# Weight look-ahead, buffers, broadcast rows and residual of a hybrid layer moved around the end of token mixing

### What is the reference?

```python
mix = _merge(fourier, ol_h, gate_pre, w_four_proj, w_hgrn_proj, w_out, b_out)   # y @ w_o + b_o
xl = _layernorm(ALPHA * xl + mod[2] * mix, ln_post_g[0], ln_post_b[0])
hl2 = _modulate(xl, mod[3], mod[4])
xl = _layernorm(ALPHA * xl + mod[5] * _mlp(hl2, w1, b1, w2, b2), ln_post_g[1], ln_post_b[1])
```

### Which lines change?

- Splits run three units ahead from `hgrn` 0 on and four ahead in the MLP; before, two.
- The four extra `raw` and `high` buffers come into use at `hgrn` 0, not at `out` 0 (`deep`). `hgrn` 0 and 1 now load into `more2` and `more3`, which are free after `mix`; `hgrn` 2, `out` 0, `out` 1 and `hgrn` 3 take the buffers of `four` 0 to 3, `out` 2 that of the last strip, `out` 3 and 4 the other two of `more`, and `out` 5 to 7 those of `hgrn` 0 to 2.
- The low part of `out` 2's unit and of `mlp1` 0's unit is taken on VectorE; before, on GpSimd.
- All five `first_rows` are requested at `mix`, after ScalarE's square. The other seven rows are requested one each at `mlp1` 0 to 6.
- The five parts of the first residual run at `hgrn` 0, 1, 2, `out` 0 and `out` 1, at the end of VectorE's work of the step; those of the second at `mlp1` 12 to 16.

```diff
+LOOK_MIX, LOOK_MLP = 3, 4
+PART_AT = {("hgrn", 0): 0, ("hgrn", 1): 1, ("hgrn", 2): 2, ("out", 0): 3, ("out", 1): 4}
...
-PARTS, PART0 = 5, 3
+PARTS, PART0 = 5, 12
...
-        step("out", k, take=[w("wo", k, "gpsimd" if k in (1, 2, 4) else "vector")])
+        step("out", k, take=[w("wo", k, "gpsimd" if k in (1, 4) else "vector")])
...
-        step("mlp1", n, take=[w("w1", n, "gpsimd" if n < 3 else "vector")])
+        step("mlp1", n, take=[w("w1", n, "gpsimd" if n in (1, 2) else "vector")])
...
-        deep = min(u for kind, a, take in plan for u in take if kind == "out")
+        deep = min(u for kind, a, take in plan for u in take if kind == "hgrn")
+        mlp = min(u for kind, a, take in plan for u in take if kind == "mlp1")
...
-            while upto < len(units) and self.ring[upto] <= seen + LOOK and all(
+            while upto < len(units) and self.ring[upto] <= seen + (
+                    LOOK_MLP if upto >= mlp else LOOK_MIX if upto >= deep else LOOK) and all(
...
-            second_rows = ((5, d["g1"]), (6, d["b1p"]), (7, res[1]))
+            second_rows = ((5, d["g1"]), (6, d["b1p"]), (7, res[1]), (0, d["b_ada"][5 * D:6 * D]), (1, d["b_mlp2"]), (2, d["g2"]), (4, d["b2p"]))
...
                     nc.scalar.activation(osq[:], oT[:], ACT.Square).then_inc(s["sq_s"], 1)
+                    for m, src in first_rows:
+                        load_rows(m, src, s["ld_rows"])
...
-                    if a[0] >= 1:
-                        load_rows(*first_rows[a[0] - 1], s["ld_rows"])
...
-                    if n < 2:
-                        load_rows(*first_rows[n + 3], s["ld_rows"])
-                    if n == 2:
-                        act.wait_ge(s["o_lo"], 1)
-                    if n >= 2:
-                        load_rows(*second_rows[n - 2], s["ld_rows2"])
-                elif kind == "out" and a[0] == 2:
-                    load_rows(*second_rows[2], s["ld_rows2"])
...
-                    act.wait_ge(s["z1n"], 2)
-                    for m, src in ((0, d["b_ada"][5 * D:6 * D]), (1, d["b_mlp2"]), (2, d["g2"]), (4, d["b2p"])):
-                        load_rows(m, src, s["ld_rows3"])
                 elif kind == "mlp1":
                     hidden(a[0], u)
+                    if a[0] == 0:
+                        act.wait_ge(s["o_lo"], 1)
+                        act.wait_ge(s["z1n"], 2)
+                    if a[0] < 7:
+                        load_rows(*second_rows[a[0]], s["ld_rows2"])
...
-                elif kind == "out" and 0 <= a[0] - 2 < PARTS:
-                    if a[0] == 2:
-                        dve.wait_ge(s["ld_rows"], 5 * 16)
-                    residual(a[0] - 2, xt, rows[0], rows[1], rows[3], rows[4], rows[2])
...
-                        dve.wait_ge(s["ld_rows2"], 3 * 16)
-                        dve.wait_ge(s["ld_rows3"], 4 * 16)
+                        dve.wait_ge(s["ld_rows2"], 7 * 16)
...
+                if (kind, a[0] if a else None) in PART_AT:
+                    part = PART_AT[kind, a[0]]
+                    if part == 0:
+                        dve.wait_ge(s["ld_rows"], 5 * 16)
+                    residual(part, xt, rows[0], rows[1], rows[3], rows[4], rows[2])
```

More of the change, by code:

```diff
@@ L362, in build_program @@
         o_s o_hi o_lo fo_ev y_s y_hi y_lo mv1_s std1_s nmr1_s z1a z1n t2_mm t2_ev t2_odd rows_mm h_hi h_lo m1_ev m1_sq g_hi g_lo mv2_s
-        std2_s nmr2_s zn0 z2n st_out ld_small ld_prow ld_posc ld_ctx ld_xin ld_bv ld_mask ld_rows ld_rows2 ld_rows3 vstep cons okeys_s cols_s sil0 st_x1""".split()
+        std2_s nmr2_s zn0 z2n st_out ld_small ld_prow ld_posc ld_ctx ld_xin ld_bv ld_mask ld_rows ld_rows2 vstep cons okeys_s cols_s sil0 st_x1""".split()
     s = {n: sem(n) for n in names}
@@ L1649, in _ @@
             pool.wait_ge(s["zn0"], 1)
-            pool.wait_ge(s["ld_rows3"], 4 * 16)
+            pool.wait_ge(s["ld_rows2"], 7 * 16)
             nc.gpsimd.tensor_tensor(z[:, 0, :], z[:, 0, :], rows[2][:], ALU.mult).then_inc(s["zn0"], 1)
```

### What did one profiled run look like?

How to read it: one execution, slowest core, us unless ns; L and a number is a source line. 1 busy time by engine, 2 the same in 40 slices (tenths; PEclk the granted TensorE clock), 3 DMA queues, 4 the chain that set the end, 5 groups by cost and what they waited for, 6 DMA issues and landing times. The chain is left out here.

```text
span 797.2 us, 11292 instructions; the slowest of 8 cores (783.5 to 797.2 us)
## 1 busy us (share of the span) xinstructions
PE 724.9 (91%) x4520; PEld 635.1 (80%) x4520; DVE 512.6 (64%) x677; ACT 373.2 (47%) x557; POOL 251.7 (32%) x153
## 2 busy tenths in 40 slices
PE   5839999999999999999899889998759999999994
PEld 2218888878889799889799889898548999999983
DVE  4978684375276686589778698645784753443446
ACT  1775566633244444344316254343416656555551
POOL 4651104421111311230215246425513433233332
PEclk9999999999999999999899899999988999999997
DMA  8979573657146458436124234339926555555511
GB/s 257 330 245 291 212 230 106 211 178 244 54 159 215 155 160 257 158 114 224 67 80 138 93 120 130 130 86 230 364 112 213 185 185 187 187 188 189 192 37 53
DMA packets 37827, 138.77 MB, mean 174 GB/s; under 512 B 4176, under 2 KB 4176, under 8 KB 37488
## 3 DMA queue, kind: packets, MB, share of 16 engines
q1 hardware_dynamic: 31392, 114.65, 44.8%
q0 software_dynamic: 4560, 16.79, 6.1%
q10 hardware_dynamic: 1824, 6.62, 2.6%
HBM read 129.65 MB, written 8.40 MB: 173 GB/s over the span
## 5 line engine op out<-in xcount | busy, mean ns | idle before, releaser
L458 PE MATMUL bank<-xs,low 128*128 128x256 f32 (+1 forms) x624 | 184.6, 296 | 0.0
L456 PE MATMUL bank<-xs,high 128*128 128x256 f32 (+1 forms) x592 | 178.9, 302 | 2.5 <-DVE low L1112 2.5
L457 PE MATMUL bank<-xs,high 128*128 128x256 f32 (+1 forms) x592 | 175.6, 297 | 0.0
L1112 DVE TENSOR_TENSOR low<-raw,high 128x1024 fp32r<-128x1024 f32 x75 | 107.2, 1432 | 87.1 <-ACT high L846 85.5
L846 ACT CAST high<-raw 128x1024 fp32r<-128x1024 f32 x105 | 109.6, 1047 | 43.0 <-PE bank L458 22.0
L458 PEld LDWEIGHTS bank<-xs,low 128*128 128x128 f32 x624 | 120.7, 193 | 2.5
L456 PEld LDWEIGHTS bank<-xs,high 128*128 128x128 f32 x592 | 114.8, 194 | 6.7 <-DVE low L1112 3.3
L1588 POOL TENSOR_TENSOR low<-raw,high 128x1024 fp32r<-128x1024 f32 x30 | 80.2, 2680 | 124.3 <-ACT high L846 124.2
L457 PEld LDWEIGHTS bank<-xs,high 128*128 128x128 f32 x592 | 114.6, 194 | 3.2 <-issue 0.2
L1592 POOL TENSOR_TENSOR xs<-xf,xs 128x1024 fp32r<-128x1024 f32 x18 | 46.9, 2603 | 174.8 <-ACT xs L873 174.8
L1592 POOL TENSOR_TENSOR gl<-mr,gh 128x256 fp32r<-128x256 f32 x32 | 24.8, 774 | 103.3 <-ACT gh L916 103.3
(11 more groups left out here) (266 smaller groups left out, 1657.9 us busy)
## 6 DMA issues: line engine op xcount, KB each, us to landing
raw<-in_w_ada SPq DMA_DIRECT2D x48, 512.0 KB, 5.7
raw<-in_w SPq DMA_DIRECT2D x35, 512.0 KB, 3.5
more<-in_w SPq DMA_DIRECT2D x29, 512.0 KB, 3.6
raw<-in_w_later SPq DMA_DIRECT2D x20, 512.0 KB, 5.9
xt<-in_x SPq DMA_DIRECT2D x16, 512.0 KB, 16.5
raw<-in_wg SPq DMA_DIRECT2D x16, 512.0 KB, 3.5
scratch_xn<-xt POOLq DMA_DIRECT2D x14, 512.0 KB, 6.5
xin<-scratch_xn POOLq DMA_DIRECT2D x7, 1024.0 KB, 6.4
```

Of the source, the lines that this page charges most:

```text
L456: nc.tensor.matmul(out, w[0], x[0], start=first, stop=False)
L457: nc.tensor.matmul(out, w[0], x[1], start=False, stop=False)
L458: return nc.tensor.matmul(out, w[1], x[0], start=False, stop=last)
L1112: nc.vector.tensor_tensor(lo, raw[ring.slot[u]][:], hi.bitcast(F32), ALU.subtract).then_inc(s["low_vector"], 1)
```

### How fast was the old version?

| what | value |
|---|---|
| median of three runs | 798.26 us (lowest 795.39) |
| the profiled execution | 799.24 us, of it a span of 797.2 us on its slowest core, core 2 |
| spans of the cores 0 to 7 | 793.6, 783.5, 797.2, 785.2, 788.3, 792.7, 786.2, 794.7 us |
| TensorE busy | 724.9 us (91% of the span) |
| VectorE, ScalarE, GpSimd busy | 512.6 (64%), 373.2 (47%), 251.7 us (32%) |
| DMA moved | 138.77 MB, mean 174 GB/s |

### What happened to the run time?

Change in run time: -0.95%.

The changed kernel takes **788.81 us** (median of four runs, 788.46 to 789.59), the kernel before 795.39, 795.84 and 798.26 beside it: a ratio of 0.9905, 95% interval 0.9879 to 0.9931. That is 1% faster and, by 2%, no change that counts. 788 us with a range of 779 to 797 was predicted. The profiled execution took 789.04 us, its span 786.9 us on its slowest core, core 0 (before: 799.24 and 797.2 on core 2). One execution of the kernel before took 872.22 us, and in some of the experiments two or more cores have a lower granted clock than the rest (0.945 against 0.98 on one chip), so ratios and times leave these out, and stages are compared on the other, undisturbed cores.

The account below looks back on a forecast made before the run. Late weights, then VectorE, were taken to bound the `out` stage, with TensorE full in the MLP. Gains of 8.0 + 0.5 + 2.2 = 10.7 us from 799.24 gave 788.5, taken as 788 (60%), range 779 to 797.

Parts of the forecast that it names:

- low parts done: first matmul of `out` 7: `out` stage: the row at 583.03, taken as the last group's start, comes 8.0 us earlier, with ends 7.0 and 16.0.
- the rest of the group: Last group of `out`: a clock that stays whole saves 0.5 us, between 0 and 2.4.
- MLP: MLP: TensorE has no gap there, so the look-ahead and row requests gain 0 us.
- end: End of the MLP: last unit's split ready before, `gl` late next; 2.2 us gained, between 1.4 and 3.2.
- Row requests at `mix`: At `mix`: five requests hold ScalarE's queue 2.0 us, covered by TensorE's work; cost nothing, without cover 2 us.
- `hgrn` 0 and 1 against the five rows: After `mix`: these weights land by 542.4 at worst, `hgrn` 0 starts at 541.6; nothing taken, other end 2 us lost.
- Weights of `out` timely: `out` stage: `w_out` units stop being late, landing within some 10 us, where they took 15.1.
- the pair VectorE and GpSimd next: `out` stage: their SBUF operations add up and are late next; TensorE waits 1 to 2.5 us at four places.
- The full sum of 31.3: First gate at 544.70 to last group: VectorE's and GpSimd's work without overlap, 31.3 us, ending at 576.0; 575 taken.
- TensorE stays the limit: Rival, `out` stage: VectorE and GpSimd interleave with far less loss; 19.7 us gained, 779 us; chance 21%.
- Weights as late as before: Rival, `out` stage: DMA rate, not row traffic, is the limit, landings stay near 15 us; 794 us; chance 12%.
- The lower clock through the stage: Rival, `out` stage: repeated short waits keep TensorE at the lower clock, group ends 4.9 us later; 803 us; chance 7%.

Follow-up runs that it names:

- e5: Changed kernel with two of the five first rows requested before `mix`, the rest at `square`, `four` 0 and 1: 784.44 us, ratio 0.9841.
- e10: e5 with splits two units ahead, not three, up to `out` 7: 789.55 us, ratio 0.9895.
- e12: e5 plus e4's low parts, two residual operations at `mix`, and splits three ahead only from `out` 0 on: 781.67 and 782.15 us.
- e4: Changed kernel with the low parts of `out` 1 and 4 on VectorE, not GpSimd: 788.12 and 788.16 us.
- e1: Changed kernel with the first residual's five parts back at `out` 2 to 6: undisturbed runs 793.64 to 795.87 us.
- e7: Changed kernel with the extra buffers and the look-ahead of three only from `out` 0 on: 788.97 us, one run.
- e8: Changed kernel with the seven later row requests back at their old places: 788.51 us, one run.
- e2: Changed kernel with splits two ahead in the MLP, not four: no total; the end takes 20.7 to 22.4 us against 19.4 to 19.7.

### Why was the prediction right in its total and where steps failed?

In absolute times of the two profiled executions:

| term | predicted | measured |
|---|---|---|
| low parts done: first matmul of `out` 7 | 8.0 | 583.03 - 577.88 = 5.2 |
| the rest of the group | 0.5 | 9.21 - 6.71 = 2.5 |
| MLP | 0 | 0.1 |
| end | 2.2 | 22.3 - 19.7 = 2.6 |
| sum | 10.7 | 799.24 - 789.04 = 10.2 (the spans differ by 10.3) |

**The row at 583.03 was misread as the group's start.** The group takes `out` 5, 6 and 7 in turn for each bank. VectorE's low parts of the three start at 569.57, 575.13 and 581.75 in the kernel before, so 583.03 is the first matmul of `out` 7, the third unit. The prediction's sum holds the low parts of all three, so it fits that row, and its partner afterwards is the one at 577.88. TensorE before, then after:

```profile
576.01 0.39 PE L456 MATMUL bank<-high,yh 128*128 128x512 f32 x1
...
578.48 0.50 PE L456 MATMUL bank<-more_high,yh 128*128 128x512 f32 x1 [1.62 <-DVE more_low L1112]
```

```profile
575.61 0.50 PE L460 MATMUL bank<-more_high,yh 128*128 128x512 f32 x1
...
576.75 0.50 PE L460 MATMUL bank<-more_high,yh 128*128 128x512 f32 x1 [0.17 <-DVE more_low L1110]
...
577.88 0.50 PE L460 MATMUL bank<-high,yh 128*128 128x512 f32 x1 [0.18 <-DVE low L1110]
```

The group itself starts only 0.4 us earlier (576.01 and 575.61); what went are the waits inside it. Even the row of `out` 7 came 5.2 us earlier and not the 7 to 10 that were to show the forecast right, because of what comes next.

**Row requests at `mix`, costed at nothing: this step failed.** The prediction took five requests at 0.40 us, 2.0 in all, with TensorE and two strips as cover, and gave the first gate of `hgrn` 0 its old time. Measured on core 0, they hold ScalarE 4.3 us:

```profile
521.67 0.36 ACTq L880 DMA_DIRECT2D rows<-scratch_res  x1
...
523.03 1.37 ACTq L880 DMA_DIRECT2D rows<-in_b_out  x1
524.43 1.53 ACTq L880 DMA_DIRECT2D rows<-in_ln_in_b  x1
```

The cover was shorter: TensorE waited 0.64 us at 528.60 and then worked at the lower clock. On four cores (0, 3, 5, 7) the fourth request took 1.37 to 1.86 us, and it is these on which `mix` to the gate takes 11.3 to 13.0 us; on the others it took 0.45 and that stretch 10.4. The first gate of `hgrn` 0 came at 548.46, not 544.70, and 4.3 later counted from `mix`.

**`hgrn` 0 and 1 against the five rows, also taken at nothing, failed on four cores.** On cores 1 to 4 the chain ahead of that gate runs through the transfer of an `hgrn` unit, 13.3 to 16.7 us long. ScalarE, which works in order, waits for it before it rounds `oT`, and TensorE then waits 0.4 to 1.9 us for the low part `ol`. ScalarE on core 1:

```profile
534.92 1.05 ACT L850 CAST more_high<-more 128x1024 fp32r<-128x1024 f32 x1 [2.89 <-DMA more<-in_whp]
```

In e5 such a unit lands in 5.1 us (median). By e5 and e10, 2.9 of core 0's 4.3 us come from where the rows are requested (28.6 to 25.7), by either way. The other 1.4 (25.7 to 24.3) the prediction did not see at all: it is the look-ahead of three. In e5 it puts a low part on GpSimd beside VectorE's work on `oT`; e12, where that is gone, gets 0.4 back, since two low parts then stand ahead of the gate.

**Weights of `out` timely, the pair VectorE and GpSimd next: right, with the size too high by 0.9 us.** Landings of 4.9 and 6.8 us stand against "within some 10". From the first gate to the row of `out` 7, 30.3 us were taken; 577.88 - 548.46 = 29.4 were measured (38.3 before). Rows of VectorE and GpSimd in the changed kernel:

```profile
552.12 3.38 POOL L1586 TENSOR_TENSOR low<-raw,high 128x1024 fp32r<-128x1024 f32 x1
...
553.28 0.69 DVE L1361 TENSOR_TENSOR gates<-gates,bank 128x512 f32<-128x512 f32 x1
554.00 2.05 DVE L1369 TENSOR_TENSOR gates<-gates 128x512 f32<-128x512 f32 x1
...
565.58 3.19 POOL L1586 TENSOR_TENSOR more_low<-more,more_high 128x1024 fp32r<-128x1024 f32 x1 [1.28 <-ACT more_high L850]
566.55 3.30 DVE L1110 TENSOR_TENSOR more_low<-more,more_high 128x1024 fp32r<-128x1024 f32 x1
```

The operation with a bank as input runs beside GpSimd at its 0.69 us; the next, on SBUF alone, takes 2.05 in place of 0.69; two low parts stand 3.2 and 3.3 us. So the rule of the Trainium skill (SBUF — State Buffer, "Who interferes with whom") holds here for pairs of operations, as the prediction used it. The full sum of 31.3 is too high by 1.9 us; e4 shows where in part, since by it a low part on GpSimd costs some 1.8 us (an estimate, 1.23 + 1.1 / 2) and not 2.35. Waits of 2.24, 1.50 and 1.46 us answer to the "1 to 2.5" at `hgrn` 3, `out` 2 and `out` 3; the fourth, at the group, shrank to 0.17 and 0.18.

**The reason was incomplete.** "What is late next" was right, but the prediction costed the residual as a load that its new place moves ahead of the gates, without asking what the old place would have cost once weights came in time. e1 and e10 answer: with the residual late 36.7 us, with the short look-ahead 35.4, with both moved 29.7. The gains are not additive; the timelines of e1 and e10 fit this, as each edit brings SBUF work of VectorE beside GpSimd's low parts for the MLP. The earlier buffers and the later row requests, which the prediction's argument on landing times leaned on, are worth nothing singly (e7, e8).

**The clock in the group: mis-sized.** From the row of `out` 7 to its last matmul the group ran at 1.00 and took 6.71 us (584.59 - 577.88), 2.5 less than before. The upper end of 2.4 came, not the 0.5 that was taken: that VectorE's `close` would fill most of the difference did not hold for TensorE. VectorE's own stretch from the first close to z gained 1.1 us.

**The end: right.** The wait is for `gl`, as said (0.96 us at 769.56), and no matmul at the lower clock follows; 2.6 us of the 1.4 to 3.2.

**Rivals.** TensorE stays the limit fell (6.21 of 10 us busy from 560 on). Weights as late as before fell (4.9 us). The lower clock through the stage fell: 1.00 from 550 to 590 with waits of 2.24 us. That the total was close is luck: the unseen loss of 4.3 us met 0.5 us gained ahead of `mix`, a stretch 0.9 us, a group 2.0 us and an end 0.4 us shorter than taken.

### What carries over to other kernels?

Requests are work of the engine that issues them: don't put broadcast rows in a burst ahead of the splits of a critical stage, but one at a time, from the moment that their places are free (2.9 us on core 0 here). A burst also delays the weights that are requested beside it. Where two engines share SBUF, plan for both as one: move vector work into the idle time that precedes a chain of gates, and look far enough ahead that the slower engine's low parts don't meet it. A change of several parts is worth undoing one part at a time, since here the place of the residual and the look-ahead carried the gain of the stage, the burst of rows cost 3 us, and two parts did nothing alone.

### What did the runs show of the hardware that was not expected?

A request on ScalarE's queue took 0.33 to 0.36 us alone in e5. In the burst of five 512 KB broadcasts the first three took 0.36 to 0.46 us, the fourth 0.45 to 1.86 and the fifth 0.71 to 1.55, over the eight cores. The Trainium skill (DMA: Bandwidth & Descriptors, "Issuing engines are not separate DMA queues") says that requests of all engines end on the same DMA engines and interleave; the trace agrees, as the `hgrn` units on SyncE's queue took 15.4 us while ScalarE's rows were under way, and 5.1 in e5.

TensorE's clock fell after a wait of 0.64 us, and held through one of 2.24. Its timeline on core 0 (start, duration; the pitch is the distance of starts):

```profile
526.12 1.84 PE L685 MATMUL bank<-mean,osq 128*128 128x2 f32 x16
528.60 0.35 PE L460 MATMUL bank<-fh,high 128*128 128x256 f32 x1 [0.64 <-DVE low L1110]
...
529.64 0.41 PE L462 MATMUL bank<-fh,low 128*128 128x256 f32 x1
529.86 0.42 PE L460 MATMUL bank<-fh,high 128*128 128x256 f32 x1
...
560.83 0.36 PE L460 MATMUL bank<-oh,high 128*128 128x256 f32 x1 [2.24 <-DVE low L1110]
```

From 529.64 the pitch of 256-column matmuls is 0.21 to 0.22 us instead of 0.12, that is, 1.2 in place of 2.4 GHz. What stood ahead of the short wait were sixteen matmuls of two columns; ahead of the long one, full products. That alone does not decide it: in the same execution core 5 waited 0.77 us behind the same sixteen and stayed at 1.00, and at the end of e2 a wait of 2.26 to 2.28 us behind full products was followed by a pitch of 0.43 on cores 3, 4, 5 and 7, and of 0.23 on cores 2 and 6. What does decide it stays open.
